# The delta stage of an encoder trunk: where groups of diagonal blocks are prepared, inverted, scaled and stored

## The chip, the cores and the metric

One Trainium2 chip, one core of it. The metric is the device time of one execution in microseconds; the kernel before took 4239.79 us (median of three, 4237.34 to 4242.03).

## The reference

Two layers. Each normalizes x (2048 tokens, width 1024), projects it, and runs two branches, a bidirectional gated DeltaNet (4 heads, keys and values of 128) and grouped-query attention; both are gated, joined, projected back and added. The change touches the DeltaNet alone:

```
def _gated_delta_rule(q, k, v, g, beta):          # forward, and once more on the reversed sequence
    gc = jnp.cumsum(...)                          # log decay within a chunk
    decay = jnp.exp(jnp.where(incl, gc[..., :, None] - gc[..., None, :], -jnp.inf))
    lower = jnp.where(strict, jnp.einsum('bnhid,bnhjd->bnhij', k_beta, kc) * decay, 0.0)
    a_mat = lower + jnp.eye(C)
    rhs = jnp.concatenate([vc * bc, k_beta * jnp.exp(gc)[..., None]], axis=-1)
    sol = lax.linalg.triangular_solve(a_mat, rhs, left_side=True, lower=True, unit_diagonal=True)
    u, w = sol[..., :Dv], sol[..., Dv:]
    attn = jnp.einsum('bnhid,bnhjd->bnhij', qc, kc) * decay
    def step(state, inp):
        v_new = u_i - jnp.einsum('bhcd,bhde->bhce', w_i, state)
        o_i = einsum(q_i * exp(g_i), state) + einsum(a_i, v_new)
        state = state * jnp.exp(g_last)[..., None] + jnp.einsum('bhcd,bhce->bhde', k_dec, v_new)
        return state, o_i
```

## The kernel before

`delta_net` runs once per layer, between the preparation of decays and the attention. It takes chunks of 128 tokens (NC = 16), both directions ("sides") together: step j handles chunk j forward and chunk 15 - j backward, with 4 heads each. All work is written out by hand, one program per engine, joined by semaphores; each engine, and the SP queue with its DMAs, runs strictly in its own order.

**The local loop**, n = 0 to 15, takes the chunks from both ends inwards (0, 15, 1, 14, ...). PE makes the products of keys with keys and with queries, DVE (`products`) multiplies them with the decays into `w` and `att`, ACT scales the values, POOL makes the logs (`token_logs`). The queue stores the four diagonal 32x32 blocks of every head (`store_blocks`) to DRAM as `w_blk`.

**Groups of lanes.** The triangular system is inverted for the 32x32 blocks by elimination, with one block per partition (a lane). Five groups hold the blocks of steps 0-1, 2-5, 6-9, 10-13 and 14-15 (GROUP_STEPS); a group of two steps fills 32 lanes a side, one of four steps 64. Each goes through the same chain:

- `load_lanes(g)` (queue): blocks from `w_blk`, once the stores of its chunks have landed.
- `prepare_lanes(g)` (DVE): two products into `lane_mat`. It waits for that load.
- `identity(g)` (POOL), then `eliminate`, 31 columns of two dependent instructions each, which grow to 256 elements in the middle and shrink again. Group 0's are done by DVE inside the local loop (LOCAL_COLS, steps n = 6 to 13), group 1's all by POOL behind its local loop, those of groups 2 to 4 by POOL in the steps of the scan (SCAN_COLS: step, then group and count).
- `scale_lanes(g)` (DVE) and `turn_lanes(g)` (ACT), when all 62 instructions are done.
- `store_lanes(g)` (queue): four DMAs to `d_blk`, two of `lane_mat` (they count in dt_stored), one of `lane_inv` and one of `lane_raw` (dd_stored).

The lanes' buffers are two: groups 0, 2, 4 share one and 1, 3 the other, so `load_lanes(g)` waits for both kinds of store of group g - 2.

**The scan**, j = 0 to 15. For step j+1 the queue has brought `dt` (`load_dt`, from `lane_mat`'s stores) and `dd` (`load_dd`). Both wait for the stores of the step's whole group (`load_blocks`). In step j PE issues, 16 instructions for both sides: `known(j)`, `carried(j)`, `off_diagonal(j+1)` (needs `dt` of j+1), `solve(j)`, `turn_k(j+1)` (keys), `substitute(j+1, 1)` (needs `dd`), `output(j)`, `substitute(j+1, 2)`, `state_step(j)`, `substitute(j+1, 3)`. DVE's order is `remainder(j)`, `masked_blocks(j+1)`, `update(j+1, 1)`, `visit(j)`, `update(j+1, 2)`, `new_state(j)`, `update(j+1, 3)`, then `prepare_lanes` for the steps in PREPARED and `scale_lanes` for those in SCALED; from step 9 on mean squares of the step before stand in front of `remainder`. Ahead of step 0 come `off_diagonal(0)` and the three substitutions of step 0, with `prepare_lanes(2)` between the first update and the second, and `scale_lanes(1)` behind the last. `visit(j)` waits for `store_part(j - 1)`. POOL masks the scores of the next step (`masked_scores`) behind its columns of the step.

The queue's order ahead of the scan is `load_lanes(1)` and `load_kq(0)` at n = 12, `store_lanes(0)`, `load_dt(0)`, `load_dd(0)`, `load_kq(1)` at n = 14, then `load_dt(1)`, `load_lanes(2)`, `load_dd(1)`, `store_lanes(1)`. In step j: `load_kq(j+2)`, a store in STORED, `load_dt(j+2)`, `store_y`, `load_lanes` for LANES_IN, `store_part`, `load_dd(j+2)`.

Of the kernel before, what the change touches and what calls it, by code (L numbers as in the profile page):

```python
# [18 lines left out]
NC = SEQ // P  # L19
# [588 lines left out]
def token_inputs(nc, a, c, l):  # L608
# [4 lines left out]
    with ExitStack() as stack, semaphores(nc, names) as s:  # L613
# [21 lines left out]
        with nc.Block() as block:  # L635
# [62 lines left out]
            def _(dve):  # L698
# [78 lines left out]
COLS = BLK - 1  # L777
PARTS = 2 * COLS
LOCAL_COLS = {6: (0, 3), 7: (0, 4), 8: (0, 4), 9: (0, 4), 10: (0, 4), 11: (0, 4), 12: (0, 4), 13: (0, 4)}
SCAN_COLS = {0: [(2, 10)], 1: [(2, 12)], 2: [(2, 9), (3, 3)], 3: [(3, 12)], 4: [(3, 12)], 5: [(3, 4), (4, 6)], 6: [(4, 12)],  # L780
             7: [(4, 13)]}
PREPARED = {1: 3, 4: 4}
SCALED = {2: 2, 5: 3, 7: 4}
STORED = {3: 2, 6: 3, 8: 4}
LANES_IN = {1: 3, 4: 4}


# [47 lines left out]
def delta_net(nc, a, c, l):  # L835
# [6 lines left out]
    with ExitStack() as stack, semaphores(nc, names) as s:  # L842
# [29 lines left out]
        with nc.Block() as block:  # L872

            @block.sync
            def _(sp):
# [15 lines left out]
                def load_lanes(g):  # L891
                    first, last = GROUP_STEPS[g]
                    for k in range(min(g + 1, 3)):
                        sp.wait_ge(s[f"w_stored{k}"], 16 * N_BLK * (GROUP_READY[k] - ([0] + GROUP_READY)[k]))
                    if g >= 2:
                        sp.wait_ge(s["dt_stored"], 32 * (g - 1))
                        sp.wait_ge(s["dd_stored"], 32 * (g - 1))
                    sp.dma_start(lanes.raw(g)[0:(last - first) * CHUNK_LANES],
                                 a.w_blk[first:last].rearrange("c h b s t -> (c h b) s t")).then_inc(s[f"lane_loaded{g % 2}"], 16)
                    for m in range(last - first):  # L900
                        lo = HALF_LANES + m * CHUNK_LANES
                        sp.dma_start(lanes.raw(g)[lo:lo + CHUNK_LANES],
                                     a.w_blk[chunk_of(1, first + m)].rearrange("h b s t -> (h b) s t")) \
                            .then_inc(s[f"lane_loaded{g % 2}"], 16)
# [90 lines left out]
                for n in range(NC):  # L995
                    store_blocks(n)
                    if n + 3 < NC:
                        load_kqv(n + 3)
                    if n == 4:
                        load_lanes(0)  # L1000
                    if n == 12:
                        load_lanes(1)
                        load_kq(0)
                    if n == 14:
                        sp.wait_ge(s["zeroed"], 2)
                        store_lanes(0)
                        load_dt(0)
                        load_dd(0)
                        load_kq(1)
                load_dt(1)  # L1010
                load_lanes(2)
                load_dd(1)
                store_lanes(1)
                for j in range(NC):
                    if j + 2 < NC:
                        load_kq(j + 2)
                    if j in STORED:
                        store_lanes(STORED[j])
                    if j + 2 < NC:
                        load_dt(j + 2)  # L1020
                    if j > FIRST_VISITS:
                        store_y(j - 1)
                    if j in LANES_IN:
                        load_lanes(LANES_IN[j])
                    if j < FIRST_VISITS:
                        store_part(j)
                    else:
                        load_z(j)
                    if FIRST_VISITS <= j + 1 < NC:
                        load_part(j + 1)  # L1030
                    if j + 2 < NC:
                        load_dd(j + 2)
# [141 lines left out]
            def _(act):  # L1174
# [55 lines left out]
                for n in range(NC):  # L1230
                    if n + 1 < NC:
                        token_decays(n + 1)
                    values(n)
                    if n == 14:
                        turn_lanes(0)
                for side in SIDES:
                    keys(side, 0)
                act.wait_ge(s["att"], NC)
                turn_lanes(1)
                for j in range(NC):  # L1240
                    for side in SIDES:
                        decayed_state(side, j)
# [14 lines left out]
            def _(pool):  # L1257
# [54 lines left out]
                for n in range(NC):  # L1312
# [3 lines left out]
                    if n == 5:  # L1316
                        for tile in (dt, dd):
                            nc.gpsimd.memset(tile[:], 0.0).then_inc(s["zeroed"], 1)
                        for side in SIDES:
                            nc.gpsimd.memset(state[:, side], 0.0).then_inc(s[f"state{side}"], 1)  # L1320
                eliminate(1, 0, COLS)
                pool.wait_ge(s["att"], NC)
                for side in SIDES:
                    masked_scores(side, 0)
                done = [0] * len(GROUP_STEPS)
                for j in range(NC):
                    if j > FIRST_VISITS:
# [19 lines left out]
            def _(dve):  # L1347
# [100 lines left out]
                for n in range(NC):  # L1448
                    products(n)
                    if n == 6:  # L1450
                        prepare_lanes(0)
                    if n == 14:
                        scale_lanes(0)
                    if n in LOCAL_COLS:
                        g, count = LOCAL_COLS[n]
                        eliminate(g, done, count)
                        done += count
                    if n == 13:
                        prepare_lanes(1)
                for side in SIDES:  # L1460
                    masked_blocks(side, 0)
                for k in (1, 2, 3):
                    for side in SIDES:
                        update(side, 0, k)
                    if k == 1:
                        prepare_lanes(2)
                scale_lanes(1)
                for j in range(NC):
                    more = j + 1 < NC
                    if j > FIRST_VISITS:  # L1470
                        for side in SIDES:
                            mean_squares(side, j - 1)
                    for side in SIDES:
                        remainder(side, j)
                    if j > FIRST_VISITS:
                        inverse_root(j - 1)
                    if more:
                        for side in SIDES:
                            masked_blocks(side, j + 1)
                    if j > FIRST_VISITS:  # L1480
                        for side in SIDES:
                            gate(side, j - 1)
                    if more:
                        for side in SIDES:
                            update(side, j + 1, 1)
                    for side in SIDES:
                        visit(side, j)
                    if more:
                        for side in SIDES:
                            update(side, j + 1, 2)  # L1490
                    for side in SIDES:
                        new_state(side, j)
                    if more:
                        for side in SIDES:
                            update(side, j + 1, 3)
                    if j in PREPARED:
                        prepare_lanes(PREPARED[j])
                    if j in SCALED:
                        scale_lanes(SCALED[j])
                for side in SIDES:  # L1500
# [705 lines left out]
```

## Time and profile before

| | |
|---|---|
| median of three runs | 4239.79 us (4237.34 to 4242.03) |
| profiled execution, its own time | 4244.3 us |
| its span | 4242.5 us |
| PE busy | 3863.7 us (91%) |
| DVE busy | 2702.6 us (64%) |
| ACT busy | 1859.4 us (44%) |
| POOL busy | 671.6 us (16%) |
| mean granted TensorE clock | 0.956 of full |
| keys and queries, `dn_sb_kq<-proj` | 64 loads of 512 KB, 4.8 us to landing |

Times in the rows are microseconds from the span's start. PE's busy time is that of pipelined matmuls, so 91% isn't 91% of its peak. The delta stage of the first layer begins near 746 and ends near 1171, that of the second begins near 2821.

### The profile page before, as it was taken

Reading aid. Unit: us, or ns where it says so; the run is one execution under the profiler, and the core shown is the slowest. Engines: PE = TensorE matmul, PEld = TensorE weight load, DVE = VectorE, ACT = ScalarE, POOL = GpSimd, SP = SyncE. Lnnn points to the kernel's source line nnn. Section 1 sums busy time; section 2 is a strip of 40 time slices with the busy share of each in tenths; the row PEclk is TensorE's granted clock in tenths of the full one; section 3 lists DMA queues with packets and bytes.
Section 4 is the critical chain, followed back from the end, with each engine's and each line's share of the span. In section 5 each row is a group of like instructions: output and inputs, shape, how many; then the busy total and the mean of one; then the engine's idle time right before and its main releaser. Section 6 shows DMA issues by size and latency. Waiting matters only on the chain. (4 is left out here: it accounts for less than half of the span.)

```text
span 4242.5 us, 57577 instructions
## 1 busy us (share of the span) xinstructions
PE 3863.7 (91%) x19722; PEld 3079.8 (73%) x19722; DVE 2702.6 (64%) x3343; ACT 1859.4 (44%) x2599; POOL 671.6 (16%) x760
## 2 busy tenths in 40 slices
PE   4999997689979999998989999966997999999896
PEld 3788886479957776766768888855996677777674
DVE  5553045557779999985265410826776999999743
ACT  3321111335557777772132211122553777777511
POOL 0011100487500000000000111026953000000000
PEclk9999998889989999999989999987998999999998
DMA  6111154545550000005332121744454200000335
GB/s 249 68 69 65 59 174 169 161 112 143 141 163 22 25 24 25 21 14 176 114 114 74 60 74 65 264 132 110 139 153 128 113 25 21 25 24 21 85 145 223
DMA packets 338168, 423.04 MB, mean 100 GB/s; under 512 B 106248, under 2 KB 255880, under 8 KB 315600
## 3 DMA queue, kind: packets, MB, share of 16 engines
q1 hardware_dynamic: 335120, 399.93, 29.7%
q10 hardware_dynamic: 2880, 20.97, 1.2%
q8 instruction: 94, 1.54, 0.1%
q14 instruction: 74, 0.61, 0.0%
HBM read 272.89 MB, written 147.91 MB: 99 GB/s over the span
## 5 line engine op out<-in xcount | busy, mean ns | idle before, releaser
L1746 DVE TENSOR_REDUCE att_sb_part<-att_banks 128x1 f32<-128x512 f32 x992 | 680.7, 687 | 101.2 <-PE att_banks L1631 87.3
L1733 ACT ACTIVATE att_sb_probs<-att_banks 128x1024 f32<-128x1024 f32 x512 | 525.1, 1026 | 312.3 <-PE att_banks L1659 312.2
L1764 DVE TENSOR_TENSOR att_sb_p_lo<-att_sb_probs,att_sb_p_hi 128x1024 fp32r<-128x1024 f32 x512 | 622.8, 1216 | 19.3 <-ACT att_sb_p_hi L1737 19.2
L1737 ACT ACTIVATE att_sb_p_hi<-att_sb_probs 128x1024 fp32r<-128x1024 f32 x512 | 544.1, 1063 | 16.1
L328 PE MATMUL proj_banks<-proj_sb_h_hi,proj_sb_w_hi 128*128 128x512 f32 x1600 | 510.9, 401 | 6.3 <-DVE proj_sb_w_lo L476 6.3
L328 PE MATMUL proj_banks<-proj_sb_h_lo,proj_sb_w_hi 128*128 128x512 f32 x1600 | 507.4, 398 | 0.0
L328 PE MATMUL proj_banks<-proj_sb_h_hi,proj_sb_w_lo 128*128 128x512 f32 x1600 | 507.2, 398 | 0.0
L1040 PE MATMUL dn_banks<-dn_sb_room 128*128 128x128 f32 x3072 | 377.1, 282 | 60.0 <-DMA dn_sb_room<-proj 28.6
L1040 PEld LDWEIGHTS dn_banks<-dn_sb_room 128*128 128x128 f32 x3072 | 365.6, 197 | 82.4 <-DMA dn_sb_room<-proj 39.0
L1659 PE MATMUL att_banks<-att_sb_q,att_sb_k 68*128 68x512 f32 x1024 | 409.1, 400 | 0.0
L1658 PE MATMUL att_banks<-att_sb_q,att_sb_k 128*128 128x512 f32 x1024 | 406.6, 397 | 1.9 <-DVE att_sb_q L1758 1.9
L1676 PE MATMUL att_banks<-att_sb_p_hi,att_sb_v_hi 128*65 128x512 f32 x1024 | 403.1, 394 | 1.4 <-DVE att_sb_p_lo L1764 1.4
L1676 PE MATMUL att_banks<-att_sb_p_lo,att_sb_v_hi 128*65 128x512 f32 x1024 | 402.6, 393 | 0.0
L1631 PE MATMUL att_banks<-att_sb_k,att_sb_q 128*128 128x512 f32 x992 | 399.2, 404 | 1.6 <-DVE att_sb_part L1746 1.6
L1676 PE MATMUL att_banks<-att_sb_p_hi,att_sb_v_lo 128*65 128x512 f32 x1024 | 400.6, 391 | 0.0
L381 POOL TENSOR_TENSOR proj_sb_sq<-proj_sb_out 128x2048 f32<-128x2048 f32 x28 | 100.8, 3601 | 1857.3 <-ACT proj_sb_out L424 1302.8
L328 PEld LDWEIGHTS proj_banks<-proj_sb_h_hi,proj_sb_w_hi 128*128 128x128 f32 x1600 | 289.7, 190 | 57.1 <-issue 7.1
L328 PEld LDWEIGHTS proj_banks<-proj_sb_h_lo,proj_sb_w_hi 128*128 128x128 f32 x1600 | 291.6, 189 | 52.5
L328 PEld LDWEIGHTS proj_banks<-proj_sb_h_hi,proj_sb_w_lo 128*128 128x128 f32 x1600 | 291.6, 189 | 52.3
L476 DVE TENSOR_TENSOR proj_sb_w_lo<-proj_sb_w_raw,proj_sb_w_hi 128x1024 fp32r<-128x1024 f32 x52 | 69.0, 1327 | 402.5 <-ACT proj_sb_w_hi L403 402.5
L408 ACT ACTIVATE proj_sb_out<-proj_banks 128x1024 f32<-128x1024 f32 x56 | 57.5, 1027 | 530.3 <-PE proj_banks L328 530.3
L1631 PEld LDWEIGHTS att_banks<-att_sb_k,att_sb_q 128*128 128x128 f32 x992 | 189.7, 191 | 77.5 <-DVE att_sb_part L1746 5.5
(236 smaller groups left out, 5644.2 us busy)
## 6 DMA issues: line engine op xcount, KB each, us to landing
proj<-proj_sb_out SPq DMA_DIRECT2D x40, 1024.0 KB, 4.5
dn_sb_kq<-proj SPq DMA_DIRECT2D x64, 512.0 KB, 4.8
proj_sb_w_raw<-in_w_in SPq DMA_DIRECT2D x52, 516.0 KB, 5.1
dn_sb_room<-proj SPq DMA_DIRECT2D x32, 768.0 KB, 5.0
att_sb_q<-att_q SPq DMA_DIRECT2D x64, 256.0 KB, 2.9
ahead_delta<-x_res SPq DMA_DIRECT2D x16, 1024.0 KB, 6.7
x_res<-ahead_delta SPq DMA_DIRECT2D x16, 1024.0 KB, 4.1
proj_sb_pad<-proj SPq DMA_DIRECT2D x24, 512.0 KB
```

The costliest lines, as they stand in the source:

```text
L328: mm = nc.tensor.matmul(ps[:, 2 * half + n, :], w[:, u, k, :], h[:, k, at:at + QB], start=(k == 0 and w is w_hi and h is h_hi), stop=(k == ...
L381: nc.gpsimd.tensor_tensor(sq[:], out[:, u, :], out[:, u, :], ALU.mult).then_inc(s["squared"], 1)
L476: nc.vector.tensor_tensor(w_lo[:, u].rearrange("p k m -> p (k m)"), w_raw[:, u, 0:KT * P], w_hi[:, u].rearrange("p k m -> p (k m)").bitcas ...
L1040: mm = nc.tensor.matmul(out[:, h, :], left[:, h, :], right[:, h, :], start=True, stop=True)
L1631: nc.tensor.matmul(ps[:, 4 + u % 2, :], q1[:, slot, tile * P:(tile + 1) * P], k1[:, slot % 2, keys * QB:(keys + 1) * QB], start=True, stop ...
L1658: nc.tensor.matmul(out, k1[:, slot % 2, keys], q1[:, slot, :], start=True, stop=False)
L1659: mm = nc.tensor.matmul(out, k2[:, slot % 2, keys], q2[:, slot, :], start=False, stop=True)
L1676: mm = nc.tensor.matmul(ps[0:DH + 1, 6 + kv, :], part_v[:, kv, tile, 0:DH + 1], part_p[:, at, m, :], start=opens, stop=(tile == NC - 1 and ...
L1733: nc.scalar.activation(probs[:, pair % 2], ps[:, 2 * (pair % 2):2 * (pair % 2) + 2, :], ACT.Exp, scale=SCALE).then_inc(s["exp_done"], 1)
L1737: nc.scalar.activation(p_hi[:, pair % SLOTS], probs[:, pair % 2], ACT.Copy).then_inc(s["hi_done"], 1)
L1746: nc.vector.tensor_reduce(part[:, w // NQ, w % NQ:w % NQ + 1], ps[:, 4 + w % 2, :], AX.X, ALU.max) \
L1764: nc.vector.tensor_tensor(p_lo[:, pair % SLOTS], probs[:, pair % 2], p_hi[:, pair % SLOTS].bitcast(F32), ALU.subtract).then_inc(s["lo_done ...
```

## The change

It does six things. `scale_lanes(0)`, `turn_lanes(0)` and the queue's `store_lanes(0)`, `load_dt(0)`, `load_dd(0)` go from n = 14 to n = 13, the scaling ahead of `prepare_lanes(1)`; `load_lanes(1)` goes from n = 12 to n = 11, and `load_kq(1)` behind the local loop. Group 1's columns are cut in three: 0-3 on POOL, 4-10 on DVE behind the local loop, 11-30 on POOL behind `masked_scores(0)`. `scale_lanes(1)` and `turn_lanes(1)` go to the end of step 0. `prepare_lanes(2)` goes to step 0, between `update(1, 1)` and `visit(0)`. Columns, scales and stores of groups 2 to 4 are spread anew: group 2 is scaled at the end of step 3 and stored in step 4, group 3 at 6 and in 7, group 4 at 8 and in 9. In each step of the scan the queue issues `load_dt(j+2)` ahead of `load_kq(j+2)`.

```diff
--- before.py
+++ after.py
@@ -777,11 +777,12 @@
 COLS = BLK - 1
 PARTS = 2 * COLS
 LOCAL_COLS = {6: (0, 3), 7: (0, 4), 8: (0, 4), 9: (0, 4), 10: (0, 4), 11: (0, 4), 12: (0, 4), 13: (0, 4)}
-SCAN_COLS = {0: [(2, 10)], 1: [(2, 12)], 2: [(2, 9), (3, 3)], 3: [(3, 12)], 4: [(3, 12)], 5: [(3, 4), (4, 6)], 6: [(4, 12)],
-             7: [(4, 13)]}
+SECOND_COLS = [(0, 4), (4, 7), (11, COLS - 11)]
+SCAN_COLS = {0: [(2, 5)], 1: [(2, 12)], 2: [(2, 13)], 3: [(2, 1), (3, 11)], 4: [(3, 12)], 5: [(3, 8), (4, 4)], 6: [(4, 13)],
+             7: [(4, 14)]}
 PREPARED = {1: 3, 4: 4}
-SCALED = {2: 2, 5: 3, 7: 4}
-STORED = {3: 2, 6: 3, 8: 4}
+SCALED = {0: 1, 3: 2, 6: 3, 8: 4}
+STORED = {4: 2, 7: 3, 9: 4}
 LANES_IN = {1: 3, 4: 4}
 
 
@@ -998,26 +999,26 @@
                         load_kqv(n + 3)
                     if n == 4:
                         load_lanes(0)
+                    if n == 11:
+                        load_lanes(1)
                     if n == 12:
-                        load_lanes(1)
                         load_kq(0)
-                    if n == 14:
+                    if n == 13:
                         sp.wait_ge(s["zeroed"], 2)
                         store_lanes(0)
                         load_dt(0)
                         load_dd(0)
-                        load_kq(1)
+                load_kq(1)
                 load_dt(1)
                 load_lanes(2)
                 load_dd(1)
                 store_lanes(1)
                 for j in range(NC):
-                    if j + 2 < NC:
-                        load_kq(j + 2)
                     if j in STORED:
                         store_lanes(STORED[j])
                     if j + 2 < NC:
                         load_dt(j + 2)
+                        load_kq(j + 2)
                     if j > FIRST_VISITS:
                         store_y(j - 1)
                     if j in LANES_IN:
@@ -1231,12 +1232,11 @@
                     if n + 1 < NC:
                         token_decays(n + 1)
                     values(n)
-                    if n == 14:
+                    if n == 13:
                         turn_lanes(0)
                 for side in SIDES:
                     keys(side, 0)
                 act.wait_ge(s["att"], NC)
-                turn_lanes(1)
                 for j in range(NC):
                     for side in SIDES:
                         decayed_state(side, j)
@@ -1318,10 +1318,11 @@
                             nc.gpsimd.memset(tile[:], 0.0).then_inc(s["zeroed"], 1)
                         for side in SIDES:
                             nc.gpsimd.memset(state[:, side], 0.0).then_inc(s[f"state{side}"], 1)
-                eliminate(1, 0, COLS)
+                eliminate(1, *SECOND_COLS[0])
                 pool.wait_ge(s["att"], NC)
                 for side in SIDES:
                     masked_scores(side, 0)
+                eliminate(1, *SECOND_COLS[2])
                 done = [0] * len(GROUP_STEPS)
                 for j in range(NC):
                     if j > FIRST_VISITS:
@@ -1449,22 +1450,19 @@
                     products(n)
                     if n == 6:
                         prepare_lanes(0)
-                    if n == 14:
-                        scale_lanes(0)
                     if n in LOCAL_COLS:
                         g, count = LOCAL_COLS[n]
                         eliminate(g, done, count)
                         done += count
                     if n == 13:
+                        scale_lanes(0)
                         prepare_lanes(1)
+                eliminate(1, *SECOND_COLS[1])
                 for side in SIDES:
                     masked_blocks(side, 0)
                 for k in (1, 2, 3):
                     for side in SIDES:
                         update(side, 0, k)
-                    if k == 1:
-                        prepare_lanes(2)
-                scale_lanes(1)
                 for j in range(NC):
                     more = j + 1 < NC
                     if j > FIRST_VISITS:
@@ -1483,6 +1481,8 @@
                     if more:
                         for side in SIDES:
                             update(side, j + 1, 1)
+                    if j == 0:
+                        prepare_lanes(2)
                     for side in SIDES:
                         visit(side, j)
                     if more:
```

## Rows read from the trace of the kernel before

**Rows 1.** PE's timeline, first layer, steps -1 to 1: start us, us, what [idle before <-releaser]
```profile
856.38 3.75 PE L1040 MATMUL dn_banks<-c_sq_acc,dn_sb_w 128*128 128x128 f32 x16 [16.91 <-DMA c_sq_acc<-d_blk]
...
862.69 2.10 PE L1040 MATMUL dn_banks<-dn_sb_room 128*128 128x128 f32 x16
...
904.99 2.56 PE L1040 MATMUL dn_banks<-c_sq_acc,dn_sb_w 128*128 128x128 f32 x16 [1.89 <-DMA c_sq_acc<-d_blk]
...
911.16 1.95 PE L1040 MATMUL dn_banks<-c_sq_acc,dn_sb_room 128*128 128x128 f32 x16
```

**Rows 2.** DVE's timeline, first layer, end of the local loop to step 0
```profile
835.00 1.22 DVE L1373 TENSOR_TENSOR dn_sb_lane_mat<-dn_sb_lane_raw,dn_sb_lane_beta 64x1024 f32<-64x1024 f32 x1 [3.75 <-DMA dn_sb_lane_raw<-w_blk]
...
868.77 1.45 DVE L1373 TENSOR_TENSOR dn_sb_lane_mat<-dn_sb_lane_raw,dn_sb_lane_beta 64x1024 f32<-64x1024 f32 x1 [5.19 <-DMA dn_sb_lane_raw<-w_blk]
870.25 2.11 DVE L1375 TENSOR_TENSOR dn_sb_lane_mat<-dn_sb_lane_raw,dn_sb_lane_beta 64x1024 f32<-64x1024 f32 x1
...
879.89 2.94 DVE L1380 TENSOR_TENSOR dn_sb_lane_mat<-dn_sb_lane_inv,dn_sb_lane_beta 64x1024 f32<-64x1024 f32 x1 [2.25 <-POOL dn_sb_lane_inv L1284]
...
885.04 2.16 DVE L1389 SCALAR_TENSOR_TENSOR dn_sb_room<-dn_banks,c_tok,dn_sb_vv 128x128 f32<-128x128 f32 x8
```

**Rows 3.** the SP queue's timeline, first layer, around the stores of lanes
```profile
842.60 1.30 SPq L926 DMA_DIRECT2D d_blk<-dn_sb_lane_mat  x2
...
850.59 6.76 SPq L946 DMA_DIRECT2D c_sq_acc<-d_blk  x8
...
885.10 1.18 SPq L926 DMA_DIRECT2D d_blk<-dn_sb_lane_mat  x2
...
890.00 7.13 SPq L938 DMA_DIRECT2D dn_sb_kq<-proj  x2
```

**Rows 4.** POOL's timeline, first layer, columns 11 and 30 of group 1
```profile
852.60 0.62 POOL L1282 TENSOR_TENSOR dn_sb_lane_tmp<-dn_sb_lane_mat,dn_sb_lane_inv 128x240 f32<-128x240 f32 x1
...
879.61 0.25 POOL L1284 TENSOR_TENSOR dn_sb_lane_inv<-dn_sb_lane_inv,dn_sb_lane_tmp 128x31 f32<-128x31 f32 x1
```

**Rows 5.** PE's timeline, later steps of both layers
```profile
954.58 3.74 PE L1040 MATMUL dn_banks<-dn_sb_state,dn_sb_kq 128*128 128x128 f32 x32
...
971.53 3.74 PE L1040 MATMUL dn_banks<-dn_sb_state,dn_sb_kq 128*128 128x128 f32 x32
...
989.86 3.74 PE L1040 MATMUL dn_banks<-dn_sb_state,dn_sb_kq 128*128 128x128 f32 x32
...
1031.82 3.11 PE L1040 MATMUL dn_banks<-dn_sb_room 128*128 128x128 f32 x16 [2.20 <-DVE dn_sb_room L1389]
...
3104.68 3.60 PE L1040 MATMUL dn_banks<-dn_sb_room 128*128 128x128 f32 x16 [4.06 <-DVE dn_sb_room L1389]
```

**Rows 6.** the tile lane_mat, DVE's scaling rows: duration ns min/median/max, first and last start
```profile
L1380 DVE TENSOR_TENSOR dn_sb_lane_mat<-dn_sb_lane_inv,dn_sb_lane_beta x10: 1872/2483/2955, 839.4 to 3098.4; 64x1024 f32<-64x1024 f32 x10
L1382 DVE TENSOR_TENSOR dn_sb_lane_mat<-dn_sb_lane_inv,dn_sb_lane_beta x10: 1222/1428/2144, 841.3 to 3101.3; 64x1024 f32<-64x1024 f32 x10
```

**Rows 7.** DVE's timeline, first layer, end of step 4
```profile
972.34 1.58 DVE L1373 TENSOR_TENSOR dn_sb_lane_mat<-dn_sb_lane_raw,dn_sb_lane_beta 64x1024 f32<-64x1024 f32 x1
```

**Rows 8.** windows of 2 us: PE, PEld, DVE, ACT, POOL busy, PEclk, DMA share, GB/s
```profile
847.00:849.00 2.00, 0.00 (x0) 0.00 (x0) 0.00 (x0) 0.00 (x0) 1.76 (x4) 0.50 0.13 53
...
889.00:891.00 2.00, 2.00 (x19) 2.00 (x19) 0.00 (x0) 1.62 (x6) 1.77 (x4) 0.93 0.23 70
```

**Rows 9.** timelines of the SP queue and of PE, second layer
```profile
2958.03 1.18 SPq L926 DMA_DIRECT2D d_blk<-dn_sb_lane_mat  x2
...
2982.49 1.95 PE L1040 MATMUL dn_banks<-c_sq_acc,dn_sb_room 128*128 128x128 f32 x16
```

**Rows 10.** the SP queue's own waits, 820 to 925: total us, times, longest
```profile
SPq L946 <- DMA d_blk<-dn_sb_lane_raw: 3.2, 1, 3.2
```

**Rows 11.** DMA issues: count, KB each, median us to landing
```profile
dn_sb_lane_raw<-w_blk SPq DMA_DIRECT2D x32, 64.0 KB, 3.3
```

**Rows 12.** the SP queue's timeline, first layer, step 4
```profile
962.36 0.32 SPq L898 DMA_DIRECT2D dn_sb_lane_raw<-w_blk  x1
```

## The prediction

> **What bounds the kernel now.** I read the page first (table above): no engine fills the whole span, so the change has to be judged inside the one stage that it touches, which runs twice. Next came the timeline of TensorE (PE) over the start of the scan of the first layer, to see the gaps, then that of the engine that each gap names. Write K(j) for the start of PE's `known` products of step j (the rows dn_state, dn_sb_kq).
>
> PE starts `off_diagonal(0)` at 856.38 after 16.91 us without work, waiting for the first lanes' blocks [rows 1]. The chain behind it: VectorE (DVE) ends the last local column at 835.00 - 3.75 = 831.25, stands idle for the load of the second lanes [rows 2], prepares them, scales the first, the queue stores these at 842.60 and may load them back at 850.59 [rows 3]. The third substitution then can't start, since DVE waits 5.19 us for the load of the third lanes and prepares them (868.77 to 872.36) [rows 2]. Last, DVE waits 2.25 us for GpSimd (POOL), which works through the 31 columns of group 1 until 879.86 [rows 4], scales at 879.89 and reaches `remainder(0)` only at 885.04 [rows 2]. In step 1 PE again waits, 1.89 us at 904.99, now for the blocks of step 2, which are group 1's [rows 1]: they were stored from 885.10, and the keys and queries held the queue from 890.00 to 897.13 ahead of their load [rows 3]. From step 2 on PE runs almost without a gap: 971.53 - 954.58 = 16.95 us a step [rows 5]. So two chains set the start: first lanes to step 0, and second lanes to step 2. The change shortens the first a lot. What it is worth is what it does to the second.
>
> **First lanes.** `scale_lanes(0)` moves ahead of the wait for the second load. It starts at 831.25 and takes 1.87 + 1.22 us, the least of ten, since POOL is idle there [rows 6]; it ends at 834.35, against the store at 842.60 [rows 3]: 8.25 us earlier. The queue now has in front of this store the load of lanes 1 with its wait for the blocks of chunk n=11, one load of keys and queries, and two sets of block stores, and their data is still under way. I charge 1.8 us for that (bounds 0 and 6: two issues of keys and queries held the queue for 7.13 us at 890.00 [rows 3]). `off_diagonal(0)` comes 6.4 earlier, at 850.0. PE needs 862.69 + 2.10 - 856.38 = 8.4 us to the end of the second substitution and about 1.9 more to `known(0)` [rows 1], now that nothing stands between: K(0) = 860.3. `remainder(0)` starts near 861.5 in place of 885.04. This is 23.5 us of idle time gone per layer; it is not the gain.
>
> **Group 1's columns.** Four on POOL, seven on DVE in its idle time before `off_diagonal(0)`, then, behind `masked_scores(0)`, twenty on POOL. The twenty took 852.60 to 879.86 = 27.3 us [rows 4]. They start at about 849 and end near 876. Cost nothing, as long as step 0 ends later than that. Step 0 is 16.95 us plus the third preparation (1.45 + 2.11 us [rows 2]); an equal insertion in step 4 lengthened a step from 16.95 to 18.33 [rows 5], so it costs 1.4, once, where it cost the whole stall before. DVE reaches `scale_lanes(1)` at 860.3 + 16.95 + 1.3 + 0.8 = 879.35 (0.8 is 972.34 - 971.53, from K to the end of DVE's step [rows 5, 7]). That is where it stood before, at 879.89: **the wait for group 1 isn't removed, it is moved behind step 0.**
>
> **Second lanes to step 2.** The scale takes 3.1 to 5.1 us; medians 2.48 + 1.43 = 3.9 [rows 6]. The store X is at 883.25; before 885.10. Then two things follow. The store must land before the queue loads: for group 0 that took 850.59 - 842.60 = 8.0 us, and from there to PE 856.38 - 850.59 = 5.8 [rows 1, 3]. Group 1's store is 512 KB where group 0's is 256 KB. The two-microsecond windows show 53 GB/s at a DMA share of 0.13 while group 0's is under way, and 70 GB/s at 0.23 for group 1's [rows 8]: twice the share, two against four of sixteen engines, so I take 8.9 and not twice as long.
>
> The Trainium skill (DMA: Bandwidth & Descriptors, "Why a DMA increments its semaphore by 16 and not by 1") says that a DMA is spread over the largest number up to 16 that divides the slowest dimension of both sides. That dimension is the number of chunks here, 2 and 4. By that rule, the trace's shares agree, and the larger store lands as late as the small one; without it the sum would carry some 6 us more per layer, which is the slower rival below.
>
> With the blocks ahead of the keys, `off_diagonal(2)` starts at X + 8.9 + 5.8 = 898.0, before 904.99. PE has stood for some 12 us by then. In such a gap the granted clock is 0.50, the 1.2 GHz level [rows 8], and the work behind it starts slow: `off_diagonal(0)` took 3.75 us where 1.95 is usual [rows 1]. I put 8.2 us from there to the first substitution (before: 911.16 - 904.99 = 6.2 [rows 1]). That substitution starts at 906.2, 5.0 us earlier. In the second layer X was 2958.03 and the substitution 2982.49 [rows 9], 24.5 after it, against 26.1 in the first; with the same X - 1.85 it comes at 2956.2 + 22.9, 3.4 us earlier. **Gain at the front: 8.4 us**, of 47 us of idle time removed. Bounds: 14.7 could be 13.8 (group 0's) or 19.9 (X to PE before, behind the keys), so from -3 to +14.
>
> **Group 2 stored in step 4.** `store_lanes(2)` goes from step 3 to step 4, and its chain is short now: in step 4 the queue stores group 2, waits for it to land for `load_dt(6)`, and then `load_lanes(4)` must wait for all four stores, since group 4 uses the same buffer; `prepare_lanes(4)` stays at the end of step 4. The times, from K(4): scale starts at 0.8, store at 4.2. All four landed 13.0 us after the first issue for group 0 (850.59, 1.8 of issuing, then the wait of 3.2 for the last one [rows 3, 10]). So the lanes' load starts at 17.2 to 18, is issued in 1.2 and lands 3.3 after its last issue begins [rows 11]: about 22. DVE wants it at 972.34 - 954.58 + 0.3 = 18.1 [rows 5, 7]. Before, the load was issued at 962.36, 7.8 after K(4), and cost nothing [rows 12]. The stall of 3.9 falls where the preparation has already used up the slack, so all of it reaches PE, and PE then runs slow for a while: at 1031.82, after 2.20 us of waiting, 16 products took 3.11 us where 1.95 is usual, and the transposes behind were slow as well; I take 1.8 in all [rows 5]. The preparation itself may save 1.0 (less contention). **Loss: 3.9 + 1.8 - 1.0 = 4.7 us a layer, 9.4 in all** (bounds 0, if the blocks land in 11, and 16).
>
> **Last group.** `scale_lanes(4)` goes from the end of step 7 to that of step 8. Before it cost 2.20 + 1.8 = 4.0 us in the first layer and 4.06 + 1.8 = 5.9 in the second, where POOL was still at work [rows 5]. Now POOL is done, but step 9 also has the mean squares in front of `remainder(9)`; I take 3.5 each (bounds 2 and 6). Gain 0.5 + 2.4 = 2.9. POOL's whole list doesn't bound: by its 27.3 us for the twenty longer columns a group is some 42, so 27 + 3 x 42 + 20 for the masked scores = 173 us, against nine steps of 17 and the two stalls. Loading blocks ahead of keys in the later steps costs nothing: keys land 5 us after issue and are wanted a step later. `store_part` and `load_dd` of steps 0 and 1 come behind the landed store, with some 3 us to spare. The third scale moves by one step at the same price, about 0.3.
>
> **Sum.** 8.4 - 9.4 + 2.9 = 2 us less. The profiled execution took 4244.3 us, so 4242 by the profile; it lies 4.5 over the median of the timed runs, 4239.8, and the same difference makes **4238 us**.
>
> **Rivals.**
> (a) The stall in step 4 doesn't show: the stores land in under 12 us, or DVE's slack takes the wait. Then only the front and the last group count: 4239.8 - 8.4 - 2.9 = 4228. For it: group 0's 13.0 us had block loads in the same queue; against it: they were small.
> (b) The change does all that its moves suggest, the wait at step 2 is hidden, and most of 23.5 us a layer stays: 4200. Against it is that step 2 needs blocks whose scale starts no earlier than before.
> (c) Slower: the four-chunk stores land later than I have them, as the first store's bytes would by group 0's rate. Each microsecond of this is paid at `off_diagonal(2)` and at `prepare_lanes(4)`, in both layers, so 4 us in all; from 2 to 3 us late on, the change loses. With 3 us: 4250; with the full doubling (6 and 10): 4238 + 12 + 20 = 4270. The DMA shares speak against the doubling, the keys of the next step in the same rings speak for some of it.
>
> **Chances.** Forecast 0.52, own range 4231 to 4247; (a) 0.24; (b) 0.08; (c) 0.16. A measurement can tell 0.2%, 8.5 us, from no change: faster 0.32, same 0.52, slower 0.16. Range 4222 to 4249: it leaves out (b) and the far part of (c).
>
> **What would show it.** Right: `remainder(0)` near 862 and 2935; PE idle over 10 us before `off_diagonal(2)`, released by a DMA, at 898; DVE waiting 3 to 5 us for a DMA ahead of the fifth preparation, and the step behind it over 22 us; no wait of DVE for POOL at the last scale. Wrong: `scale_lanes(1)` waiting for POOL (contention stretched the twenty columns); no DMA wait in step 4 (then (a)); `off_diagonal(2)` within 5 us of K(1) (then (b)); more than 16 us from the store of group 1 to the load (then (c)).

## The result and the profile after

The change made the kernel slower by 0.24%: ratio 1.0024, 95% interval 1.0015 to 1.0034, medians 4250.87 us against 4241.89 in nine runs each. That is 10 us by the ratio (6 to 14). I had forecast 4238 us and no difference, in a range of 4222 to 4249. The time lies outside, on the other side. The profiled execution after, 4258.03 us, was the slowest of its nine, 7 us over their median; the one before, 4244.3, lay 2.4 over the median of its nine.

The page of the kernel after, its span and first section:

```profile
span 4256.2 us, 57577 instructions
...
PE 3874.7 (91%) x19722; PEld 3087.8 (73%) x19722; DVE 2707.1 (64%) x3371; ACT 1859.5 (44%) x2599; POOL 649.7 (15%) x732
```

Nothing shows there. PE is 11 us busier with the same 19722 instructions, which fits the mean granted clock of 0.953 against 0.956: the same products, more of them at the lower clock. The stage has to be read step by step. First PE's timeline at the start of the scan, first layer, which answers to [rows 1]:

```profile
848.59 3.75 PE L1041 MATMUL dn_banks<-c_sq_acc,dn_sb_w 128*128 128x128 f32 x16 [9.90 <-DMA c_sq_acc<-d_blk]
...
896.83 3.78 PE L1041 MATMUL dn_banks<-c_sq_acc,dn_sb_w 128*128 128x128 f32 x16 [16.46 <-DMA c_sq_acc<-d_blk]
...
903.99 1.95 PE L1041 MATMUL dn_banks<-c_sq_acc,dn_sb_room 128*128 128x128 f32 x16
...
912.92 3.74 PE L1041 MATMUL dn_banks<-dn_sb_state,dn_sb_kq 128*128 128x128 f32 x32
```

`off_diagonal(0)` starts at 848.59, 7.8 us earlier. The wait behind step 0 is the 16.46 us in front of 896.83. `known(2)` is at 912.92, 7.2 us before the 920.10 of the kernel before. DVE's timeline, against [rows 2]:

```profile
829.85 1.86 DVE L1381 TENSOR_TENSOR dn_sb_lane_mat<-dn_sb_lane_inv,dn_sb_lane_beta 64x1024 f32<-64x1024 f32 x1
...
833.00 1.22 DVE L1374 TENSOR_TENSOR dn_sb_lane_mat<-dn_sb_lane_raw,dn_sb_lane_beta 64x1024 f32<-64x1024 f32 x1
...
860.05 2.16 DVE L1390 SCALAR_TENSOR_TENSOR dn_sb_room<-dn_banks,c_tok,dn_sb_vv 128x128 f32<-128x128 f32 x8 [0.21 <-PE dn_banks L1041]
...
877.59 1.96 DVE L1381 TENSOR_TENSOR dn_sb_lane_mat<-dn_sb_lane_inv,dn_sb_lane_beta 64x1024 f32<-64x1024 f32 x1
```

The first lanes are scaled ahead of the second preparation, `remainder(0)` starts at 860.05, and `scale_lanes(1)` at 877.59 waits for nobody. The queue, against [rows 3]:

```profile
834.78 1.31 SPq L927 DMA_DIRECT2D d_blk<-dn_sb_lane_mat  x2
...
842.76 6.77 SPq L947 DMA_DIRECT2D c_sq_acc<-d_blk  x8
...
880.90 1.18 SPq L927 DMA_DIRECT2D d_blk<-dn_sb_lane_mat  x2
...
890.95 1.79 SPq L947 DMA_DIRECT2D c_sq_acc<-d_blk  x4
892.78 2.96 SPq L939 DMA_DIRECT2D dn_sb_kq<-proj  x2
```

Group 1's store goes out at 880.90, the load of its blocks at 890.95. POOL's twenty columns, against [rows 4]:

```profile
846.92 0.62 POOL L1282 TENSOR_TENSOR dn_sb_lane_tmp<-dn_sb_lane_mat,dn_sb_lane_inv 128x240 f32<-128x240 f32 x1 [5.01 <-DVE dn_sb_lane_inv L1369]
...
874.07 0.25 POOL L1284 TENSOR_TENSOR dn_sb_lane_inv<-dn_sb_lane_inv,dn_sb_lane_tmp 128x31 f32<-128x31 f32 x1
```

They end at 874.3, 3.3 us ahead of need. POOL stood 5.01 us for DVE's seven. Now the later steps, against [rows 5]; the rows of state and keys are `known(5)`, `known(6)`, `known(8)` and `known(9)`:

```profile
964.59 3.74 PE L1041 MATMUL dn_banks<-dn_sb_state,dn_sb_kq 128*128 128x128 f32 x32
...
977.01 3.79 PE L1041 MATMUL dn_banks<-dn_sb_room 128*128 128x128 f32 x16 [6.89 <-DVE dn_sb_room L1390]
...
990.52 3.74 PE L1041 MATMUL dn_banks<-dn_sb_state,dn_sb_kq 128*128 128x128 f32 x32
...
1024.85 3.74 PE L1041 MATMUL dn_banks<-dn_sb_state,dn_sb_kq 128*128 128x128 f32 x32
...
1036.46 3.78 PE L1041 MATMUL dn_banks<-c_sq_acc,dn_sb_room 128*128 128x128 f32 x16 [3.43 <-DMA c_sq_acc<-d_blk]
...
1048.26 3.74 PE L1041 MATMUL dn_banks<-dn_sb_state,dn_sb_kq 128*128 128x128 f32 x32
...
1055.60 3.50 PE L1041 MATMUL dn_banks<-dn_sb_room 128*128 128x128 f32 x16 [1.82 <-DVE dn_sb_room L1390]
```

Step 5 takes 25.9 us (990.52 - 964.59), behind 6.89 us in which DVE is late; step 8 takes 23.4, with 3.43 us of waiting for blocks and, at 3.78 in place of 1.95 us for 16 products, slow work behind; the granted clock there is 0.50, the 1.2 GHz level (1036.46 to 1040.00). DVE's row in step 4, against [rows 7]:

```profile
972.66 1.22 DVE L1374 TENSOR_TENSOR dn_sb_lane_mat<-dn_sb_lane_raw,dn_sb_lane_beta 64x1024 f32<-64x1024 f32 x1 [7.17 <-DMA dn_sb_lane_raw<-w_blk]
```

A table of what each part brought, from PE's `known` rows of both executions (after minus before; a minus is a gain):

| stretch | layer 1 | layer 2 | forecast, both |
|---|---|---|---|
| up to `known(2)` | -7.2 | -5.1 | -8.4 |
| steps 2 to 4 | +0.2 | +0.2 | 0 |
| step 5 (lanes of group 4) | +7.6 | +8.4 | +9.4 |
| steps 6 and 7 | +0.1 | -0.7 | 0 |
| steps 8 and 9 | +6.0 | +2.7 | -2.9 |
| sum | +6.7 | +5.5 | -2 |

The second layer is counted from its first products (2826.81 before, 2839.14 after), so what lies between the layers is left out. The sum is 12.3 us, inside the 6 to 14 that the ratio allows. That the spans of these two executions differ by nearly the same, 13.7, is in part chance: between the last `known` row of layer 1 and the first products of layer 2 the execution after is 5.5 us longer (1680.2 against 1674.7), and behind the scan of layer 2 it is 4.1 shorter. In the eleven runs below that stretch takes 1674.7 to 1679.4 us whatever was edited, so I take it as scatter, and it is a reason to trust the step rows more than the spans.

### The profile page after: what moved, and what is told of

Read it like the earlier page. It is cut to its first block and busy times, and to the rows that moved or that the text cites. A ratio compares the mean times of both kernels' runs of the same rounds, so it can differ in the third digit from the quotient of the medians.

```text
span 4256.2 us, 57577 instructions
## 1 busy us (share of the span) xinstructions
PE 3874.7 (91%) x19722; PEld 3087.8 (73%) x19722; DVE 2707.1 (64%) x3371; ACT 1859.5 (44%) x2599; POOL 649.7 (15%) x732
```

## The experiments

All ran in three batches, each beside the kernel before on the same chip, five rounds each; a time is the median, "us" against before is the ratio's, and runs of different batches are compared by their ratios. In the quoted expectations, "the third run" is the run with groups 2 and 3 put back. Letters: theory A, the loss sits where a lane store now stands in front of a load that the step needs; theory B, the new order of the queue within a step causes it; A2, from the fifth run on, is A with one thing added: the new order gains in step 1 and loses only where a step also has a lane store.

**Group 2 put back.**

```
-SCAN_COLS = {0: [(2, 5)], 1: [(2, 12)], 2: [(2, 13)], 3: [(2, 1), (3, 11)], ...
+SCAN_COLS = {0: [(2, 5)], 1: [(2, 12)], 2: [(2, 14)], 3: [(3, 11)], ...
-SCALED = {0: 1, 3: 2, 6: 3, 8: 4}      STORED = {4: 2, 7: 3, 9: 4}
+SCALED = {0: 1, 2: 2, 6: 3, 8: 4}      STORED = {3: 2, 7: 3, 9: 4}
```

> The changed kernel with group 2 put back: its last column in step 2, scaled at the end of step 2, stored in step 3; everything else as changed. Theory A (the loss sits where the stores of a group now stand directly in front of a load that needs the queue: 7.6 us a layer in step 4, where the load of group 4's lanes comes 7 us late): DVE's wait for that load goes, step 5 starts 17 to 18 us after step 4 in place of 25.5, and the time falls by some 15 us, to 4236. Theory B (the loss comes from loading the blocks ahead of the keys and queries in each step): the stall only changes its place, time within 3 us of the changed kernel's 4251.

Measured 4235.71, ratio 0.9990 (0.9978 to 1.0003). That is 14 us less than the changed kernel, forecast 15. Step 5 takes 18.0 us in place of 25.9:

```profile
960.74 3.74 PE L1041 MATMUL dn_banks<-dn_sb_state,dn_sb_kq 128*128 128x128 f32 x32
...
978.71 3.74 PE L1041 MATMUL dn_banks<-dn_sb_state,dn_sb_kq 128*128 128x128 f32 x32
```

As theory A has it.

**Group 3 put back.**

```
-SCALED = {0: 1, 3: 2, 6: 3, 8: 4}      STORED = {4: 2, 7: 3, 9: 4}
+SCALED = {0: 1, 3: 2, 5: 3, 8: 4}      STORED = {4: 2, 6: 3, 9: 4}
```

> The changed kernel with group 3 put back: scaled at the end of step 5, stored in step 6; group 2 stays late. Theory A: PE's wait of 3.4 us for blocks in step 8 goes, since the queue then has no lane store in step 7, where it must also wait for the landing of the first half's parts; step 8 takes 17 us and not 23.4, 12 to 13 us less in all, 4238; the stall in step 4 stays. Rival (the wait in step 8 comes from the wait for the parts alone): it stays, 4251.

Measured 4241.44, ratio 1.0000 (0.9990 to 1.0009). Step 8 takes 16.95 us in both layers. Theory A again, with a smaller gain over the changed kernel than expected (10 us by the ratio, not 12 to 13): in the first layer PE now waits 1.1 us in step 7.

```profile
1012.98 2.05 PE L1041 MATMUL dn_banks<-c_sq_acc,dn_sb_room 128*128 128x128 f32 x16 [1.11 <-DMA c_sq_acc<-d_blk]
```

**Both put back.**

```
-SCALED = {0: 1, 3: 2, 6: 3, 8: 4}      STORED = {4: 2, 7: 3, 9: 4}
+SCALED = {0: 1, 2: 2, 5: 3, 8: 4}      STORED = {3: 2, 6: 3, 9: 4}      (columns as in the first)
```

> Both put back: group 2 scaled at the end of step 2 and stored in step 3, group 3 at 5 and in 6. Theory A: the two effects add, 4251 - 15 - 13 = 4223, which is below the kernel before by 18 us; what is left of the change is its front, 5 to 7 us a layer, and a cheaper last group. Theory B: no better than 4245.

Measured 4222.53, ratio 0.9955 (0.9941 to 0.9969). This version beats both kernels, the one before by 19 us. PE's gaps of 0.8 us and more in it, first layer, from the end of step 0 on:

```profile
895.31 3.78 PE L1041 MATMUL dn_banks<-c_sq_acc,dn_sb_w 128*128 128x128 f32 x16 [16.57 <-DMA c_sq_acc<-d_blk]
...
970.12 2.19 PE L1041 MATMUL dn_banks<-dn_sb_room 128*128 128x128 f32 x16 [1.53 <-DVE dn_sb_room L1390]
...
1041.38 2.19 PE L1041 MATMUL dn_banks<-dn_sb_room 128*128 128x128 f32 x16 [2.02 <-DVE dn_sb_room L1390]
```

The wait for group 1's blocks is still there, the two later ones have shrunk to 1.5 us and gone, and what is left at the last scale is 2.0.

**Keys first again, in the changed kernel.**

```
+                    if j + 2 < NC:
+                        load_kq(j + 2)
                     if j in STORED:
                         store_lanes(STORED[j])
                     if j + 2 < NC:
                         load_dt(j + 2)
-                        load_kq(j + 2)
```

> The changed kernel with the queue's order in a step put back: keys and queries ahead of the blocks; all else as changed. Theory A: the load of the blocks of step 2 comes behind two loads of 512 KB, PE starts off_diagonal(2) some 4 to 5 us later in each layer, 4259 to 4261. Theory B (the new order causes the loss): the waits in steps 4 and 8 shrink and the time falls to 4245 or less.

Measured 4241.82, ratio 1.0002 (0.9992 to 1.0012): 9 us faster than the changed kernel, where I expected 8 to 10 slower. Theory A's half was right and was not the whole. PE, the queue and DVE of this run:

```profile
901.33 3.78 PE L1042 MATMUL dn_banks<-c_sq_acc,dn_sb_w 128*128 128x128 f32 x16 [19.52 <-DMA c_sq_acc<-d_blk]
```

```profile
882.33 1.18 SPq L927 DMA_DIRECT2D d_blk<-dn_sb_lane_mat  x2
...
887.24 7.11 SPq L939 DMA_DIRECT2D dn_sb_kq<-proj  x2
894.47 4.55 SPq L947 DMA_DIRECT2D c_sq_acc<-d_blk  x4
```

```profile
974.91 1.33 DVE L1375 TENSOR_TENSOR dn_sb_lane_mat<-dn_sb_lane_raw,dn_sb_lane_beta 64x1024 f32<-64x1024 f32 x1 [4.77 <-DMA dn_sb_lane_raw<-w_blk]
```

In step 1 the old order costs 3.1 us more a layer, somewhat less than the 4 to 5 expected: 901.33 - 882.33 = 19.0 us from store to use, against 896.83 - 880.90 = 15.9. But DVE's wait in step 4 is 4.77 in place of 7.17, and step 8 takes 18.3 in place of 23.4 us (second layer 17.3 in place of 23.5). The order that helps in step 1 makes both later stalls worse: with the blocks first, the keys' 1 MB is issued behind the landing of the store, just ahead of the lanes, or ahead of the part and the blocks.

**The order alone, in the kernel before.**

```
-                        load_kq(j + 2)          (ahead of the store)
                         load_dt(j + 2)
+                        load_kq(j + 2)
```

> The kernel before with one thing of the change: in each step of the scan the queue loads the blocks ahead of the keys and queries. Theory A2 (the order gains in step 1, where the blocks' load comes straight behind the store of group 1, and loses only where a lane store and a load that DVE waits for share a step): off_diagonal(2) no longer waits, 1.9 and 0.8 us plus the slow products behind, so 2 to 3 us a layer less, 4234 to 4237; steps 3 to 8 as before. Theory B (the order costs in every step): 4245 or more.

Measured 4241.69, ratio 1.0002 (0.9992 to 1.0012): no difference, a miss. In the first layer the wait in step 1 went (step 1 takes 17.0 us, before 20.7), but the gain was lost again by the end of step 8; in the second layer step 1 was 18.0 us already and stayed at 17.9. DVE's last scale there:

```profile
1022.25 2.90 DVE L1379 TENSOR_TENSOR dn_sb_lane_mat<-dn_sb_lane_inv,dn_sb_lane_beta 64x1024 f32<-64x1024 f32 x1 [3.03 <-POOL dn_sb_lane_inv L1283]
```

It waits 3.03 us for POOL, where it was 0.51 before (second layer 3.04, before 2.40). Step 8 takes 24.0 us, before 21.1. POOL's list is the same as before, so a scan that gains time in step 1 meets it at the last group. The changed kernel has moved that scale by a step, and there the wait is gone (DVE's row at 1049.06 names none). This speaks for keeping group 4 late; no run puts group 4 back in the changed kernel, so how much of the front's gain hangs on it isn't shown.

**Blocks ahead of the parts.**

```
-                    if FIRST_VISITS <= j + 1 < NC:
-                        load_part(j + 1)
                     if j + 2 < NC:
                         load_dd(j + 2)
+                    if FIRST_VISITS <= j + 1 < NC:
+                        load_part(j + 1)
```

> The changed kernel, but the queue issues load_dd(j+2) ahead of load_part(j+1). Theory A2 (the wait in step 8 is the queue standing in step 7 for the landing of the last part, with the blocks of step 9 behind it, late because five lane-store and key issues stand ahead): PE's wait of 3.4 us in step 8 goes, step 8 takes 17 us, 12 us less in all, 4239. Rival (the blocks are late by the store's own traffic): wait stays within 1 us, 4249 to 4251.

Measured 4242.30, ratio 1.0002 (0.9993 to 1.0012), step 8 17.0 us in both layers. The queue around it:

```profile
1024.82 1.10 SPq L965 DMA_DIRECT2D dn_part<-dn_sb_room  x2
1026.03 2.21 SPq L947 DMA_DIRECT2D c_sq_acc<-d_blk  x4
1029.99 0.81 SPq L973 DMA_DIRECT2D dn_sb_room<-dn_part  x2
```

The blocks of step 9 go out at 1026.03, and the queue stands for the part's landing only behind them. This settles the cause of the wait in step 8: the blocks stood behind the wait for the part, in a queue that was late by then. Any one of three edits removes most or all of the 3.4 us: the lane store out of step 7 (step 8 then takes 16.95 us), the keys ahead of the store (18.3 and 17.3), or the blocks ahead of the part (17.0).

**Lanes ahead of keys in step 4.**

```
                         load_dt(j + 2)
-                        load_kq(j + 2)
+                        if j != 4: load_kq(j + 2)
                     ...
                     if j in LANES_IN:
                         load_lanes(LANES_IN[j])
+                    if j == 4: load_kq(j + 2)
```

> The changed kernel, but in step 4 the load of group 4's lanes stands ahead of the load of keys and queries. If the 7.2 us that DVE waits in step 4 are partly the keys' 1 MB in front of it, the load is issued some 2 us earlier and lands in 3 and not in 4.4 us: DVE's wait 3 to 4 us, 6 to 7 us less in all, 4244. If it is the landing of the four stores alone, the issue does not move, 4250.

Measured 4243.64, ratio 1.0008 (0.9999 to 1.0017). The queue, its waits, and DVE:

```profile
950.29 1.09 SPq L927 DMA_DIRECT2D d_blk<-dn_sb_lane_mat  x2
...
965.24 0.32 SPq L899 DMA_DIRECT2D dn_sb_lane_raw<-w_blk  x1
```

```profile
SPq L898 <- DMA d_blk<-dn_sb_lane_raw: 2.7, 1, 2.7
```

```profile
968.26 1.37 DVE L1377 TENSOR_TENSOR dn_sb_lane_mat<-dn_sb_lane_raw,dn_sb_lane_beta 64x1024 f32<-64x1024 f32 x1 [4.12 <-DMA dn_sb_lane_raw<-w_blk]
```

Here the queue really waits for the last of the four stores (2.7 us), and so dates it: 965.24 - 950.29 = 15.0 us from the first issue, where I had 13.0 to 13.8. The lanes land 3.0 us later. The load isn't issued earlier in its step than in the changed kernel, as I had expected (19.4 us after `known(4)` in both), it only lands sooner. In the changed kernel that wait is hidden behind the keys, and the lanes' load, behind their 1 MB, takes 972.66 - 966.54 = 6.1 us. So of DVE's 7.2 us, 3.1 are the keys in front of the load; the 4.1 that stay come from the stores' late landing.

**Groups put back, keys first.**

```
-SCALED = {0: 1, 3: 2, 6: 3, 8: 4}      STORED = {4: 2, 7: 3, 9: 4}
+SCALED = {0: 1, 2: 2, 5: 3, 8: 4}      STORED = {3: 2, 6: 3, 9: 4}      (columns as in the first)
+                    if j + 2 < NC:
+                        load_kq(j + 2)
                     if j in STORED:
                         store_lanes(STORED[j])
                     if j + 2 < NC:
                         load_dt(j + 2)
-                        load_kq(j + 2)
```

> Groups 2 and 3 put back (as in the third run, 4222.5), and keys and queries ahead of the blocks again. Theory A2: only step 1 is left for the order to matter, and it costs 3 us a layer there: 4228 to 4230. Theory B (the order costs in every step): below 4220.

Measured 4232.17, ratio 0.9981 (0.9971 to 0.9992), a little more than expected above 4222.5. PE waits 19.5 us in front of `off_diagonal(2)` in both layers, the run with both groups put back 16.6 and 16.4. With the stalls of steps 4 and 8 out of the way, the new order is worth some 2.5 us a layer by step 1 (38.6 against 36.2 us), so 5 us. By the ratios it is 11 us, but their intervals together leave room from about 4 to 18, so the rows and the ratios don't contradict each other.

**Blocks first in step 0 alone**, groups put back:

```
+                    if 0 < j and j + 2 < NC:
+                        load_kq(j + 2)
                     ...
                         load_dt(j + 2)
+                    if j == 0:
                         load_kq(j + 2)
```

> Groups 2 and 3 put back, and the blocks ahead of the keys in step 0 alone, keys first in all later steps. If the new order earns only in step 1, and costs a little wherever a lane store stands in the same step, this is the best of the three orders: at or up to 4 us under the 4222.5 of the third run. If the order earns in every step, it is nearer to the 4232 of keys first throughout.

Measured 4227.45, ratio 0.9955 (0.9939 to 0.9972): by the ratio the same as with blocks first throughout. Once the stores are placed well, no gain of the order outside the queue's step 0 can be seen, within some 9 us.

**All columns of group 1 on POOL.**

```
-SECOND_COLS = [(0, 4), (4, 7), (11, COLS - 11)]
+SECOND_COLS = [(0, 4), (4, 0), (4, COLS - 4)]
```

> The changed kernel, but columns 4 to 10 of group 1 stay on GpSimd (nothing for DVE behind the local loop). My step said the twenty columns end ahead of step 0: with the seven on GpSimd (8.9 us there) less the 5.0 us that it now stands idle for DVE, they end 3.9 us later, at 878.2 against 877.6 where DVE wants to scale. So 0.6 us a layer and some contention, 4251 to 4254; if GpSimd is the hidden bound of the scan, as the longer waits at the last scale suggest, 4258 or more.

Measured 4256.55, ratio 1.0026 (1.0015 to 1.0037), not to be told from the changed kernel's 1.0024; on the scale of the other times the ratio makes 4253, inside the 4251 to 4254 expected. The trace shows the small wait that now stands in front of the scale:

```profile
877.82 1.93 DVE L1381 TENSOR_TENSOR dn_sb_lane_mat<-dn_sb_lane_inv,dn_sb_lane_beta 64x1024 f32<-64x1024 f32 x1 [1.39 <-POOL dn_sb_lane_inv L1284]
```

1.39 us for POOL, with the third preparation drawn out as well; from `known(1)` to `known(2)` it takes 37.2 us in this run, in the changed kernel 36.3, and step 0 takes 18.9 against 17.7. That is 2.1 us in the first layer; in the second it is 0.8 (36.6 against 36.3, and 18.2 against 17.7), with a wait of 0.82. So giving DVE seven columns is worth 1 to 2 us a layer by the rows, too little for the times to show, and POOL isn't a hidden bound of this version.

**Both cures, groups put back.** On top of the run with both groups put back:

```
-                        load_kq(j + 2)
+                        if j != 4: load_kq(j + 2)
                     ...
                         load_lanes(LANES_IN[j])
+                    if j == 4: load_kq(j + 2)
                     ...
-                    if FIRST_VISITS <= j + 1 < NC:
-                        load_part(j + 1)
                     if j + 2 < NC:
                         load_dd(j + 2)
+                    if FIRST_VISITS <= j + 1 < NC:
+                        load_part(j + 1)
```

> Groups 2 and 3 put back, with the lanes' load of step 4 ahead of the keys and load_dd ahead of load_part: both cures together. The two stalls that they cure are already nearly gone in the third run (18.9 us for step 5, 17 for step 8), so 0 to 3 us less than its 4222.5.

Measured 4224.73, ratio 0.9962 (0.9948 to 0.9975): the same as without them.

## Why the prediction was wrong, point by point

**The front: mechanism right, gain larger than forecast.** `remainder(0)` was forecast near 862 and came at 860.05, `scale_lanes(1)` at 879.35 and came at 877.59, without a wait for POOL. The queue did cost the 1.8 us that I charged: the first lanes' scale ends at 832.97, the store goes out at 834.78, behind block stores. What came earlier is the local loop itself, whose last column ends at 829.81 in place of 831.25. In the first layer of the runs above it ends anywhere between 828.0 (the order alone, in the kernel before) and 831.6 (keys first again), so these 1.4 us are scatter and not a gain of the change. `remainder(0)` of the second layer came at 2945.74, or 2933.4 less the 12.3 us by which that layer began later; forecast 2935. The wait was moved behind step 0, as said: 16.5 us of PE idle in both layers. The first substitution of step 2 was forecast at 906.2 and came at 903.99. Gain 12.3 us in both layers, of which 1.4 are that scatter, forecast 8.4. That it isn't further off is partly luck: store to use took 15.9 us, not 14.7, and from there to the first substitution 7.2, not 8.2. From X to the load took 10.05 us, not 8.9: 512 KB land 2 us later than group 0's 256 KB, not 6 later. The rule that I took from the Trainium skill (DMA: Bandwidth & Descriptors, "Why a DMA increments its semaphore by 16 and not by 1") is on the number of engines, and this trace agrees: the DMA share is 0.12 to 0.13 under group 0's store (838 to 842) and 0.24 to 0.25 under group 1's (882 to 890), two and four of sixteen. What I worked out from it, that the larger store lands as late as the small one, was 2 us short. Rival (c)'s full doubling is out, and so are (b), by the 16.46 us wait, and (a), by the stall in step 4. That (c)'s "with 3 us: 4250" meets the measured time is chance: the stores were 1.2 and 2.0 us late, which by its own rule makes 6 us, and most of the rest came from a wait that it doesn't have.

**The stall in step 4: mechanism right, term mis-sized.** "The stall of 3.9" measured 7.17 on DVE and 6.89 on PE, the loss 16.0 us in place of 9.4. Two terms were short. The four stores land in 15.0 us; I had taken 13.0 from group 0, which is half as large, though I had stretched the first store's landing for its size. And I counted the lanes' load as landing 3.3 us after its last issue, with the keys in front of it free; they cost 3.1 us, which the run with the lanes first shows (3.0 us from issue to use in place of 6.1); the one with the keys first agrees (DVE waits 4.77 us).

**"The third scale moves by one step at the same price": this step failed.** The scale itself was as cheap as said. But I followed the scale and not what is issued behind its store, and gave the store itself no price. In step 7 the queue goes on to the keys, the last part's store and then `load_part(8)`, which waits for that store's landing, and only then `load_dd(9)`. The queue of the changed kernel in steps 4 and 7:

```profile
951.63 1.09 SPq L927 DMA_DIRECT2D d_blk<-dn_sb_lane_mat  x2
...
955.20 1.24 SPq L931 DMA_DIRECT2D d_blk<-dn_sb_lane_raw  x1
961.58 2.21 SPq L947 DMA_DIRECT2D c_sq_acc<-d_blk  x4
964.16 2.17 SPq L939 DMA_DIRECT2D dn_sb_kq<-proj  x2
966.54 0.46 SPq L899 DMA_DIRECT2D dn_sb_lane_raw<-w_blk  x1
...
1011.89 1.09 SPq L927 DMA_DIRECT2D d_blk<-dn_sb_lane_mat  x2
...
1016.80 4.47 SPq L947 DMA_DIRECT2D c_sq_acc<-d_blk  x4
1021.32 5.46 SPq L939 DMA_DIRECT2D dn_sb_kq<-proj  x2
1026.83 1.10 SPq L965 DMA_DIRECT2D dn_part<-dn_sb_room  x2
1031.93 0.80 SPq L973 DMA_DIRECT2D dn_sb_room<-dn_part  x2
1032.84 3.82 SPq L947 DMA_DIRECT2D c_sq_acc<-d_blk  x8
```

```profile
SPq L973 <- DMA dn_part<-dn_sb_room: 4.0, 1, 4.0
```

The lane store of group 3 from 1011.89, the keys held up to 1026.78, the part stored, 4.0 us of waiting for it, and the blocks of step 9 at 1032.84. PE wanted them at 1033.0. Before, no lane store stood in step 7. Step 8 takes 23.4 us where a step without a stall takes 17.0, in both layers: 12.9 us that my sum had at nothing. The last group, which now costs 5.8 us in place of 9.9 and in step 9 in place of step 8, takes 4.1 off again, which leaves +8.8 us in steps 8 and 9 where I had -2.9: 11.7 us. The stall in step 4 adds 6.6 and the front takes back 3.9, which makes the 14 that my sum missed. For group 2 I had followed the queue in this way, for group 3 I had not.

**"Loading blocks ahead of keys in the later steps costs nothing"** also failed. With groups 2 and 3 put back it holds as far as the times can tell, as the run with blocks first in step 0 alone shows. Beside late lane stores it cost: putting it back made the changed kernel 9 us faster.

**The last group** cost 3.7 us in the first layer (21.54 - 17.82 for step 9) and 2.1 in the second (19.92 - 17.83), forecast 3.5 each. POOL's list was no bound, as said, though my sum didn't show it: 173 us against nine steps of 17 and the stalls that I forecast leaves no room. In the trace `known(0)` to `known(9)` took 189.3 us, and DVE didn't wait.

## What to carry to other kernels

When a store is moved along an in-order queue, follow the queue from it to the next wait on a landing, in every step that gets one; here the loss came at the load behind that wait, and PE met it a step after the store. One change to a queue's order can gain in the step that it was made for and lose in others, so an order and the places of the stores have to be tried together. A start that is made earlier may need a later deadline for the engine with the long background list: in the kernel before, with the order alone changed, DVE waited 3.0 us for POOL at the last group. That this is why the fast kernel needs group 4 late is argued here and not shown.

## What the runs showed of the hardware that I had not expected

Four stores of 256 KB, at a DMA share of 0.24 to 0.25 (four of sixteen engines), slow the issues that come after them in the queue: in the same step two issues of keys and queries (512 KB each) took 5.5 to 7.1 us, where they take 1.1 to 1.3 us in most steps without a lane store ahead of them. Behind a wait for the first two stores to land they took 2.2 to 3.0 us.

A gap of 3.4 us was enough for PE to take 3.78 us for 16 products, the same as after 16.5 us. Gaps near 2 us went both ways: after 1.82 us the 16 products took 3.50 (granted clock 0.55 from 1055.6 to 1059.0 of the changed kernel), after 2.20 us 3.11 (0.63 from 1031.8 to 1035.0 of the kernel before), but after 2.02 us 2.19 (1.00 from 1041.38 to 1043.50 with both groups put back).
